# Modulation products inside two feed-forwards: four blocks at a time, one transpose per four

## The edit

Four blocks are now done together: for each of the eight row tiles (kk) four products, one per block, and block x has quarter x of the array to itself, so its sum is complete in PSUM and takes 128 columns of a bank instead of 512. One transpose of the 128x128 result replaces the four fold products, and VectorE picks columns 32x and 32x+1 out of it, after each group of four. The `fold` matrix is gone. The groups stand after half-units 2, 5, 8, 12, 15, 19, 22, 26, 29, 33, 36 and 40 (`MOD_AT`), each transposed three half-units later; the four slots aside are released together, and the four loads of a group stand next to each other in the list of chunks. The two transposes for the gates have a place and a mark of their own.

```diff
+MOD_AT = [2 + 38 * four // 11 for four in range(12)]
 FOURS = (4, 5, 10, 11, 0, 1, 2, 3, 6, 7, 8, 9)
...
-        for m, parts in enumerate(mod_parts()):
+        for m in range(KF):
             first[f"ffn_in{l}", m] = len(k.chunks)
             k.add_chunk(KD, 2 * P, [tiles(x)[:, :, m * P:(m + 1) * P] for x in (gate, up)])
-            for i in parts[0] + parts[1]:
-                first[f"ada{l}", i] = len(k.chunks)
-                at = 4 * FOURS[i // 4] + i % 4
-                k.add_chunk(KD, P, [modulation[:, :, at * P:(at + 1) * P]], aside=True)
+            for four in (f for f in range(12) if MOD_AT[f] // 2 == m):
+                first[f"ada{l}", four] = len(k.chunks)
+                for x in range(4):
+                    at = 4 * FOURS[four] + x
+                    k.add_chunk(KD, P, [modulation[:, :, at * P:(at + 1) * P]], aside=True)
...
-    rows, gates = A(2, BANK), A(2, P)
+    rows, gates = A(2, P), A(2, P)
...
-    bank = lambda four: k.ps[:, 5 + four % 2, :]
-    folded = k.ps[:, 7, 0:96].rearrange("p (n i) -> p n i", i=2)
+    bank = lambda four: k.ps[:, 5 + four % 2, 0:P]
+    turned = lambda four: k.ps[:, 7, 0:P] if four % 2 == 0 else k.ps[:, 7, 3 * P:4 * P]
...
     for i in range(48):
-        k.chunk_used[block_chunk(i)] = s_block(i + 1)
+        k.chunk_used[block_chunk(i)] = s_block(i // 4 + 1)
...
-            w = k.raw_chunk(block_chunk(i))
+            w = [k.raw_chunk(block_chunk(4 * four + x)) for x in range(4)]
             for kk in range(KD):
-                j = kk % 4
-                ins = pe.matmul(bank(four)[32 * j:32 * j + 32, x * P:(x + 1) * P], k.conditions[:, kk], w[:, kk],
-                                start=kk < 4, stop=kk >= KD - 4)
+                for x in range(4):
+                    ins = pe.matmul(bank(four)[32 * x:32 * x + 32], k.conditions[:, kk], w[x][:, kk], start=kk == 0,
+                                    stop=kk == KD - 1)
             ins.then_inc(*s_block.up(1))
...
-            for x in range(4):
-                ins = pe.matmul(folded[:, 4 * four + x], rows[:, four % 2, x * P:(x + 1) * P], k.fold, start=True, stop=True)
-            ins.then_inc(*s_fold.up(1))
+            pe.transpose(turned(four), rows[:, four % 2], k.ident).then_inc(*s_fold.up(1))
...
-                for i in parts[m][half]:
-                    mod_block(i)
-                    if i % 4 == 3 and i > 3:
-                        mod_fold(i // 4 - 1)
-                if m == KF - 1 and half == 0:
-                    mod_fold(11)
+                for four in range(12):
+                    if MOD_AT[four] + 3 == 2 * m + half:
+                        mod_turn(four)
+                for four in range(12):
+                    if MOD_AT[four] == 2 * m + half:
+                        mod_blocks(four)
+                if 2 * m + half == 21:
+                    turn_gates()
...
-        def mod_add(fours):
-            at, n = 4 * FOURS[fours[0]], 4 * len(fours)
-            dve.tensor_tensor(modT[:, at:at + n], folded[:, 4 * fours[0]:4 * fours[0] + n],
-                              ap(k.col(f"adab{l}", at, n), 0, [[1, n], [0, 2]]), ALU.add).then_inc(*s_modT.up(1))
+        def mod_add(four):
+            at = 4 * FOURS[four]
+            dve.wait_ge(*s_fold(four + 1))
+            dve.tensor_tensor(modT[:, at:at + 4], ap(turned(four), 0, [[32, 4], [1, 2]]),
+                              ap(k.col(f"adab{l}", at, 4), 0, [[1, 4], [0, 2]]), ALU.add).then_inc(*s_modT.up(1))
...
         for m in range(KF + 1):
...
+            while done < 12 and MOD_AT[done] + 3 < 2 * m:
+                mod_add(done)
+                done += 1
```

More of the change, by code:

```diff
@@ L57, in shape_constants @@
     c = {}
-    fold = (np.arange(P)[:, None] % 32 < 2) & (np.arange(P)[:, None] % 2 == np.arange(2)[None, :])
-    c["ident"] = np.concatenate([np.eye(P), np.eye(P)[::-1], np.kron(np.eye(2), np.eye(64)[::-1]), fold], 1).astype(f)
+    c["ident"] = np.concatenate([np.eye(P), np.eye(P)[::-1], np.kron(np.eye(2), np.eye(64)[::-1])], 1).astype(f)
     half = 64
@@ L163, in __init__ @@
         self.cols = sb("cols", [P, ncol])
-        self.perms = sb("perms_sb", [P, 3 * P + 2])
+        self.perms = sb("perms_sb", [P, 3 * P])
         self.ident, self.flip, self.flip64 = (self.perms[:, i * P:(i + 1) * P] for i in range(3))
-        self.fold = self.perms[:, 3 * P:]
         self.ones = sb("ones_sb", [P, P])
@@ L2367, in conv_ffn @@
     cw = lambda m, j: k.col(f"cw{l}", j * KF + m)
-    parts = mod_parts()
-    last = [p[1][-1] for p in parts[:-1]] + [99]
-    chunk, block_chunk = (lambda m: W[f"ffn_in{l}", m]), (lambda i: W[f"ada{l}", i])
+    chunk, block_chunk = (lambda m: W[f"ffn_in{l}", m]), (lambda i: W[f"ada{l}", i // 4] + i % 4)
     end = W[f"ffn_out{l}"]
     s_zeroed, s_gate, s_up, s_copied, s_chain, s_conv, s_gelu, s_product = stage_sems(k, f"conv{l}", "dve:zeroed", "pe:gate", "pe:up", "act:copied", "dve:chain", "dve:conv", "act:gelu", "dve:product")
-    s_block, s_rows, s_fold, s_modT, s_gates, s_y_hi, s_y_lo, s_stored = stage_sems(
-        k, f"ada{l}", "pe:mod_block", "act:mod_rows", "pe:mod_fold", "dve:modT", "dve:mod_gates", "act:y_hi", "dve:y_lo",
+    s_block, s_rows, s_fold, s_turned_gates, s_modT, s_gates, s_y_hi, s_y_lo, s_stored = stage_sems(
+        k, f"ada{l}", "pe:mod_block", "act:mod_rows", "pe:mod_fold", "pe:mod_turned_gates", "dve:modT", "dve:mod_gates", "act:y_hi", "dve:y_lo",
         "dma:stored")
@@ L2393, in _, with mod_blocks, mod_turn @@
     def _(pe):
[L2394 to L2397, removed]
+        def mod_blocks(four):
+            for x in range(4):
+                k.wait_landed(pe, block_chunk(4 * four + x))
+            for mark in k.conditions_ready if four == 0 else ():
                 pe.wait_ge(*mark)
-            if i < 8 and x == 0:
-                k.wait_bank(pe, 5 + four % 2)
-            elif x == 0:
+            if four < 2:
+                k.wait_bank(pe, 5 + four)
+            else:
                 pe.wait_ge(*s_rows(four - 1))
-            w = k.raw_chunk(block_chunk(i))
+            w = [k.raw_chunk(block_chunk(4 * four + x)) for x in range(4)]
             for kk in range(KD):
-                j = kk % 4
-                ins = pe.matmul(bank(four)[32 * j:32 * j + 32, x * P:(x + 1) * P], k.conditions[:, kk], w[:, kk],
-                                start=kk < 4, stop=kk >= KD - 4)
+                for x in range(4):
+                    ins = pe.matmul(bank(four)[32 * x:32 * x + 32], k.conditions[:, kk], w[x][:, kk], start=kk == 0,
+                                    stop=kk == KD - 1)
             ins.then_inc(*s_block.up(1))
-        def mod_fold(four):
+        def mod_turn(four):
             pe.wait_ge(*s_rows(four + 1))
@@ L2413, in mod_fold, with turn_gates @@
                 k.wait_bank(pe, 7)
[L2414 to L2418, removed]
+            else:
+                pe.wait_ge(*s_modT(four))
             if four == 5:
                 pe.wait_ge(*s_gates(1))
-            for x in range(4):
-                ins = pe.matmul(folded[:, 4 * four + x], rows[:, four % 2, x * P:(x + 1) * P], k.fold, start=True, stop=True)
-            ins.then_inc(*s_fold.up(1))
+            pe.transpose(turned(four), rows[:, four % 2], k.ident).then_inc(*s_fold.up(1))
+        def turn_gates():
+            pe.wait_ge(*s_modT(5))
+            for which in range(2):
+                x = modT[:, 16 + 24 * which:24 + 24 * which].rearrange("p a b -> p (a b)")
+                ins = pe.transpose(turned_gates[:, which * P:(which + 1) * P], x, k.ident)
+            ins.then_inc(*s_turned_gates.up(1))
         for m in range(KF):
@@ L2453, in _ @@
         for m in range(KF + 1):
-            while m and done < 12 and last[m - 1] >= 4 * done + 3:
-                act.wait_ge(*s_block(4 * done + 4))
+            while done < 12 and MOD_AT[done] < 2 * m:
+                act.wait_ge(*s_block(done + 1))
                 if done >= 2:
@@ L2483, in _ @@
         link = Chain(dve, s_chain)
-        def mod_add(fours):
-            at, n = 4 * FOURS[fours[0]], 4 * len(fours)
-            dve.tensor_tensor(modT[:, at:at + n], folded[:, 4 * fours[0]:4 * fours[0] + n],
-                              ap(k.col(f"adab{l}", at, n), 0, [[1, n], [0, 2]]), ALU.add).then_inc(*s_modT.up(1))
+        def mod_add(four):
[3 more added lines that the diff above has]
+                              ap(k.col(f"adab{l}", at, 4), 0, [[1, 4], [0, 2]]), ALU.add).then_inc(*s_modT.up(1))
         dve.memset(pad[:, :, 0:2], 0.0).then_inc(*s_zeroed.up(1))
         k.lo_until(dve, chunk(0) + 1)
-        step = 0
+        done = 0
         for m in range(KF + 1):
[L2494 to L2500, removed]
+            while done < 12 and MOD_AT[done] + 3 < 2 * m:
+                mod_add(done)
+                done += 1
+            if m == 11:
+                dve.wait_ge(*s_turned_gates(1))
                 dve.tensor_copy(gates[0:16].rearrange("p a b -> p (a b)"), turned_gates).then_inc(*s_gates.up(1))
```

(4 more changed lines are left out.)

## What the kernel has to compute

```python
D_MODEL, SEQ, D_FF, CONV_W = 1024, 512, 2816, 3

def _causal_dwconv(u, w, bias): ...      # three taps along the sequence

def _conv_ffn(h, w_in, conv_w, conv_b, w_out):   # gate half: convolved, gelu; times up half; projected
    ...

def second_block(x, c, ctx, c_ctx, ada_w, ada_b, ...):
    silu_c = jax.nn.silu(c)
    silu_cc = jax.nn.silu(c_ctx)
    for i in range(DEPTH):
        ...
        mod = (silu_c @ ada_w[i] + ada_b[i])[:, None, :]       # ada_w[i]: 1024 x 6144
        mod_c = (silu_cc @ ada_w[i] + ada_b[i])[None, None, :]
        sh_m, sc_m, g_m, sh_f, sc_f, g_f = jnp.split(mod, 6, axis=-1)
        ...
```

## The kernel as it stood

| what | value |
|---|---|
| time, median of 3 runs | 3571.46 us (3570.5 to 3572.21) |
| the profiled execution's own time | 3573.61 us |
| its span | 3571.8 us |
| mean granted TensorE clock | 0.971 of full |
| PE busy, whole span | 3328.9 us (93%) |
| DVE / ACT busy, whole span | 1396.3 us (39%) / 1226.7 us (34%) |
| PE busy in 620 to 680 us (first such feed-forward) | 60.00 of 60 us, granted clock 1.00 |
| PE busy in 1500 to 1700 us (second one) | 200.00 of 200 us, granted clock 0.99 to 1.00 |
| block products (L2406) in each feed-forward | 30.10 us busy, 768 instructions |
| fold products (L2422) in each feed-forward | 12.43 us busy, 96 instructions |
| cast L275 / subtraction L287, two each per chunk | 1030 ns / 1196 ns |
| one 0.5 MB load of `ada_w`, issue to landing | 4.1 us |
| DMA in 1602 to 1604 us / 620 to 680 us | 292 GB/s / 185 GB/s |

### Profiler output for the unedited kernel

The page is one execution under the profiler, slowest core; times in us unless marked ns, Lnnn a source line. Parts: engine busy times, 40 slices in busy tenths (PEclk is TensorE's granted clock), DMA queues, the critical chain, the costliest instruction groups (busy, mean ns, idle before and its releaser), DMA issues. The chain is left out here.

```text
span 3571.8 us, 41511 instructions
## 1 busy us (share of the span) xinstructions
PE 3328.9 (93%) x17728; PEld 2693.0 (75%) x17728; DVE 1396.3 (39%) x1953; ACT 1226.7 (34%) x1849; POOL 1.2 (0%) x6
## 2 busy tenths in 40 slices
PE   6986999999999899999998998999999989899998
PEld 5764887777877678777787865788888777578876
DVE  2753344343332634334333246531214345442233
ACT  3414454222234545422225225531113243242222
POOL 0000000000000000000000000000000000000000
PEclk9998999999999999999999999999999989999999
DMA  3221224764232023366522400322223322033322
GB/s 118 71 66 47 84 94 109 187 167 140 87 117 71 20 77 105 95 177 171 160 89 71 91 34 1 107 67 64 60 71 134 108 68 96 1 95 96 103 97 77
DMA packets 416824, 329.56 MB, mean 92 GB/s; under 512 B 23417, under 2 KB 357817, under 8 KB 416385
## 3 DMA queue, kind: packets, MB, share of 16 engines
q1 hardware_dynamic: 400640, 317.74, 29.7%
q10 hardware_dynamic: 16000, 9.18, 1.1%
HBM read 324.74 MB, written 2.15 MB: 92 GB/s over the span
## 5 line engine op out<-in xcount | busy, mean ns | idle before, releaser
L287 DVE TENSOR_TENSOR w_lo<-raw,w_hi 128x1024 fp32r<-128x1024 f32 (+1 forms) x494 | 570.1, 1196 | 969.8 <-ACT w_hi L275 969.5
L275 ACT CAST w_hi<-raw 128x1024 fp32r<-128x1024 f32 (+1 forms) x494 | 483.6, 1030 | 767.5 <-PE ps L330 579.1
L328 PE MATMUL ps<-hT_hi,w_hi 128*128 128x512 f32 (+2 forms) x1616 | 575.1, 356 | 10.7 <-DVE hT_lo L704 7.5
L329 PE MATMUL ps<-hT_lo,w_hi 128*128 128x512 f32 (+2 forms) x1616 | 567.3, 351 | 0.0
L330 PE MATMUL ps<-hT_hi,w_lo 128*128 128x512 f32 (+2 forms) x1616 | 566.9, 351 | 0.0
L328 PE MATMUL ps<-xT_hi,w_hi 128*128 128x512 f32 x1024 | 424.5, 415 | 46.2 <-DVE arena L753 27.3
L329 PE MATMUL ps<-xT_lo,w_hi 128*128 128x512 f32 x1024 | 404.1, 395 | 0.0
L330 PE MATMUL ps<-xT_hi,w_lo 128*128 128x512 f32 x1024 | 402.3, 393 | 0.0
L328 PE MATMUL ps<-w_hi,hT_hi 128*128 128x512 f32 x904 | 362.6, 401 | 28.4 <-DVE hT_lo L1205 13.9
L329 PE MATMUL ps<-w_lo,hT_hi 128*128 128x512 f32 x904 | 356.3, 394 | 0.0
L330 PE MATMUL ps<-w_hi,hT_lo 128*128 128x512 f32 x904 | 355.9, 394 | 0.0
(11 more groups left out here) (336 smaller groups left out, 3637.2 us busy)
## 6 DMA issues: line engine op xcount, KB each, us to landing
scratch_sb<-in_ada_w SPq DMA_DIRECT2D x96, 512.0 KB, 4.1
raw<-in_ffn_w_in SPq DMA_DIRECT2D x88, 512.0 KB, 6.4
raw<-in_ffn_w_down SPq DMA_DIRECT2D x30, 1024.0 KB, 5.0
raw<-in_ffn_w_gate SPq DMA_DIRECT2D x44, 512.0 KB, 4.0
raw<-in_ffn_w_up SPq DMA_DIRECT2D x44, 512.0 KB, 5.3
raw<-in_ffn_w_out SPq DMA_DIRECT2D x20, 1024.0 KB, 5.0
raw<-in_ev_w_in SPq DMA_DIRECT2D x16, 1024.0 KB, 5.3
raw<-in_xa_w_kv SPq DMA_DIRECT2D x16, 1024.0 KB, 5.5
```

The lines of the kernel that those rows point to most:

```text
L275: act.copy(self.split_chunk(c)[0][:, half], self.raw_chunk(c)[:, half]).then_inc(self.split_hi, 1)
L287: ins = dve.tensor_tensor(lo[:, half], self.raw_chunk(c)[:, half], hi[:, half].bitcast(F32), ALU.subtract)
L328: pe.matmul(out, w[0], x[0], start=first, stop=False)
L329: pe.matmul(out, w[0], x[1], start=False, stop=False)
```

## Expected

TensorE was taken as never resting in both feed-forwards; per feed-forward 47.5 us of side work would become 34.5 us (groups 30 us, transposes 4.5 us), saving 13 us, twice, 26 us: 3545 us, range 3534 to 3559 us.

## On the chip

New time over old: 0.989, so faster.

| what | before | after |
|---|---|---|
| time, median (lowest to highest) | 3570.98 us (3569.43 to 3572.21) | 3533.57 us (3530.77 to 3535.52) |
| ratio, 95% interval | | 0.989 (0.9879 to 0.9902) |
| the profiled execution's own time / span | 3573.61 / 3571.8 us | 3530.77 / 3528.9 us |
| mean granted TensorE clock | 0.971 | 0.971 |
| input stage of the first such feed-forward, from its first large product to the first of the output projection | 591.36 to 879.67: 288.3 us | 591.06 to 857.70: 266.6 us |

A forecast was written before the change was run, and what follows sets the result against it.

The forecast's parts named there:

- TensorE never rests, so its sum is the stage's sum.: Both feed-forwards with the convolution: TensorE never rests, so every microsecond put between its products counts.
- What the side task cost before, 47.5 us a feed-forward.: Modulation blocks and folds between large products: 48 blocks at 0.76 us plus 12 folds at 0.92 us, 47.5 us.
- Four blocks take four times one block's 0.57 us, 2.3 us, and the way in and out is paid once: Groups of four blocks: 4 x 0.57 = 2.3 us, plus 0.19 us paid once; twelve groups cost 30 us.
- another run of 44 small products at 34 ns each: Run elsewhere in the kernel, 1.48 us long, cited to claim that a long run need not be slower.
- Whether the layout matters: Block instructions, still in turn on four quarters of the array, were claimed to keep their own rate, 0.57 us a block.
- A transpose costs 0.35 us.: Twelve transposes and two of the gates, replacing 48 products: 0.35 us each with its transition, 4.5 us per feed-forward.
- The sum.: Per feed-forward, side work falls from 47.5 to 34.5 us: 13 us saved, twice, 26 us.
- The weights as the new danger, with 1.5 us to spare.: Tightest places, three per feed-forward: weights need 17.5 us of 19 us; late at most of 22 hand-overs would give 3579 us.

## Afterwards

### Why the direction and the mechanism were right and the gain too small

The changed kernel takes 3533.6 us in place of 3571.0 us (ratio 0.989, 0.9879 to 0.9902), and 3531.7 us in a second set of runs. The forecast was 3545 us with a range from 3534 us: half a microsecond too high at its low end, and a gain of 26 us where 37 to 41 us came. The main cause of the gain is that TensorE, which stands idle for nothing once these stages (the 22 column tiles of each feed-forward) have started, spends less on the side task: fewer visits between the large products, and a transpose for four fold products. With the grouping alone, folds kept, the kernel took 3549.7 us, so grouping brings 22.6 us and the transposes 18.0 us of the 40.7 us measured beside it (24.6 and 16.7 us of 41.3 us by the stages of the profiled executions).

- **"TensorE never rests, so its sum is the stage's sum."** Right. The two stages became 21.7 us shorter each in the profiled executions, 43.4 us in all where the spans differ by 42.9 us; nothing was given back elsewhere.
- **What the side task cost before, 47.5 us a feed-forward.** Nearly right: 288.3 us less 1056 large products at 0.2267 us (239.4 us) leave 48.9 us.
- **"Four blocks take four times one block's 0.57 us, 2.3 us, and the way in and out is paid once", 2.5 us a group.** This is the step that failed first. A group takes 1.88 us and 2.1 us with its transitions, so twelve cost 25 us and not 30 us, 10 us less over both feed-forwards. The forecast divided 0.57 us by 16 instructions and took the 36 ns for a rate. Runs of 16, 64 and 128 instructions take 0.57, 1.88 and 3.63 us: 27.3 ns for each instruction and 0.13 us fixed. So 0.13 us of every visit belonged with the transitions: a visit costs 0.33 us or somewhat more beside its instructions, not 0.19 us. Splitting each group again into four visits, with the weight slots released at the same time, cost 24 us for 72 visits by the medians, 0.33 us each, and 0.36 us each by the length of the stages. The rate could have been read beforehand: the trace of the kernel before has eight runs of two blocks, whose 32 instructions take 1.01 us, 27.5 ns for each of the second sixteen. The Trainium skill, "TensorEngine Tiling (Array Packing)", Key Properties, says that changing the tiling mode drains TensorE, and that different tiles can load weights and multiply in parallel. The trace agrees with both as far as it goes: a change in and out has a price, 0.33 to 0.36 us, and products that last 273 ns each start 27 ns apart on average. That the price is that of a drain no run here shows. The comparison with another run of 44 small products at 34 ns each was of no use: those have 64x64 weights and another form.
- **Whether the layout matters.** The forecast assumed the same rate in the new order of the quarters, and that holds: 64 instructions in the old order, in one run, take 1.89 us.
- **"A transpose costs 0.35 us."** Mis-sized too: it costs 0.12 to 0.13 us, one instruction among large products, where four folds were eight instructions with eight loads of 128x128 weights. In the kernel before they cost 0.92 us, as the forecast had it, and with the folds kept beside the new groups 0.79 us there and 0.91 us alone. With the two for the gates the transposes take under 2 us a feed-forward and not 4.5 us (fourteen at 0.35 us would even be 4.9 us, and the two for the gates were in the kernel before as well, so they belonged on neither side). The Trainium skill, "TensorE: Matmul & The Clock Gate", Terms, says of the transpose mode that it is four times faster for FP32. The trace points the same way, one instruction where an FP32 product shows two; no run here put the same transpose through an ordinary product.
- **The sum.** Per feed-forward the side task costs 266.6 - 239.4 = 27.2 us after the change, not 34.5 us, and 48.9 us before it, not 47.5 us: 21.7 us saved and not 13 us in the profiled executions. Over both feed-forwards the groups' 10 us and the transposes' 6 us, added to the forecast 26 us, make 42 us, where the medians show 37 and 41 us.
- **The weights as the new danger, with 1.5 us to spare.** Right in place and near in size. At tile 8 the low part of the weights was ready 16.7 us after the slots came free (forecast 17.5 us), and the product came after 18.4 us (forecast 19 us). Low parts are ready 0.9, 1.7 and 0.6 us ahead at tiles 3, 8 and 15 of the first feed-forward and 1.0, 2.0 and 0.8 us in the second, and no product waits. With each group split into four visits and the slots released some 4 us later, exactly these tiles waited, 1.3 to 2.7 us each and 11 us over both feed-forwards, and the kernel took 3571.7 us, as long as the kernel before; released early, with the same four visits, it took 3555.7 us. So the danger that the forecast named is real and lies a few microseconds off, but at three of the 22 hand-overs of a feed-forward, not at most of them: most of what that kernel lost went to its 72 visits.

### What to carry to other kernels

Where small products are slotted between large ones on a full TensorE, count the visits first and the instructions second: fit a fixed part and a slope from two run lengths, or at least do not read a rate from one short run. The trace of the kernel before may hold both lengths already, as it did here. Grouping makes buffers come free in lumps; work out for each place the time from release to need before choosing where the groups stand, since a few microseconds decide how much of the gain stays.

### What the runs showed of the hardware

- Products of 128 rows by 32 columns on alternating quarters add 27.3 ns each to a run at the full granted clock (1.00), from 16 to 64 and from 64 to 128 instructions and whatever the order in which the blocks use the quarters, although each lasts 273 ns in the trace. They start in fours, 7 ns apart within a four and 109 ns from four to four.
- A change from full-width products to quarter-width ones and back cost 0.33 us (medians) to 0.36 us (stages of the traces) beyond the instructions.
- A 128x128 FP32 transpose between full-width products cost 0.12 to 0.13 us, though its record lasts 0.27 us. Four fold products of only 2 columns cost 0.79 to 0.92 us: they show as eight instructions that start 0.11 us apart, each with its own load of 128x128 weights, which lasts 192 ns in the trace.
